# Feature sweeps of a transformer step: three 256-column matmuls into half a PSUM bank instead of a 512- and a 256-column one, with loops written out

**Profile.** How to read it: one execution, slowest core, us unless ns; L and a number is a source line. 1 busy time by engine, 2 the same in 40 slices (tenths; PEclk the granted TensorE clock), 3 DMA queues, 4 the chain that set the end, 5 groups by cost and what they waited for, 6 DMA issues and landing times.

```text
span 2507.5 us, 34322 instructions
## 1 busy us (share of the span) xinstructions
PE 2356.4 (94%) x12179; PEld 1818.1 (73%) x12179; DVE 1492.8 (60%) x2055; ACT 1107.1 (44%) x1529; POOL 85.9 (3%) x139
## 2 busy tenths in 40 slices
PE   5799997989999999999998999897999999999996
PEld 1366765668888887877876777665888888777775
DVE  2444445456555556666767668865655556666665
ACT  0132334334333334555554358733444444555553
POOL 1000000000000000000000011000000000000000
PEclk8799998989999999999999999998999999999998
DMA  9989880765777777666674887687455555766763
GB/s 355 330 299 323 308 316 5 276 227 189 252 251 252 250 251 258 225 250 214 223 251 150 304 285 246 240 284 274 152 189 184 196 186 178 258 220 212 249 218 117
DMA packets 296342, 592.14 MB, mean 236 GB/s; under 512 B 11569, under 2 KB 11825, under 8 KB 296017
## 3 DMA queue, kind: packets, MB, share of 16 engines
q1 hardware_dynamic: 289744, 574.77, 65.5%
q0 software_dynamic: 6528, 16.46, 2.1%
HBM read 587.76 MB, written 3.42 MB: 236 GB/s over the span
## 4 chain that ended last, share of the span: by engine, by line
PE 86%; DMA 5%; DVE 4%; ACT 2%; issue 1%; POOL 1%; DVEq 0%; SPq 0%; ACTq 0%; POOLq 0%
PE bank L539 22%; PE bank L529 15%; PE bank L531 14%; PE bank L530 14%; PE bank L541 11%; PE bank L494 6%; DMA raw<-in_w_ada 3%; PE bank L644 1%; PE bank L556 1%; PE bank L678 1%; DMA raw<-in_w_rec_in 1%; DVE w_lo L1027 1%; DVE x L1154 1%; DMA raw<-in_w_att_in 1%; POOL small L405 0%
## 5 line engine op out<-in xcount | busy, mean ns | idle before, releaser
L1027 DVE TENSOR_TENSOR w_lo<-raw,w_hi 128x1024 fp32r<-128x1024 f32 x712 | 858.0, 1221 | 512.4 <-ACT w_hi L776 511.0
L776 ACT ACTIVATE w_hi<-raw 128x1024 fp32r<-128x1024 f32 x712 | 734.0, 1051 | 725.9 <-DMA raw<-in_w_att_in 217.9
L539 PE MATMUL bank<-xt,w_hi 128*128 128x512 f32 x2560 | 907.5, 399 | 4.0 <-DVE R L1047 2.5
L541 PE MATMUL bank<-xt,w_lo 128*128 128x256 f32 x2560 | 713.4, 279 | 0.0
L529 PE MATMUL bank<-w_hi,xt 128*128 128x512 f32 x1568 | 624.9, 399 | 11.8 <-DVE w_lo L1027 4.1
L531 PE MATMUL bank<-w_hi,xt 128*128 128x512 f32 x1568 | 612.1, 390 | 0.0
L530 PE MATMUL bank<-w_lo,xt 128*128 128x512 f32 x1568 | 611.7, 390 | 0.0
L539 PEld LDWEIGHTS bank<-xt,w_hi 128*128 128x128 f32 x2560 | 480.4, 188 | 159.2 <-issue 31.9
L541 PEld LDWEIGHTS bank<-xt,w_lo 128*128 128x128 f32 x2560 | 481.9, 188 | 0.4
L529 PEld LDWEIGHTS bank<-w_hi,xt 128*128 128x128 f32 x1568 | 294.9, 188 | 150.5 <-issue 66.5
L531 PEld LDWEIGHTS bank<-w_hi,xt 128*128 128x128 f32 x1568 | 295.0, 188 | 63.4
(11 more groups left out here) (171 smaller groups left out, 916.1 us busy)
## 6 DMA issues: line engine op xcount, KB each, us to landing
raw<-in_w_ff SPq DMA_DIRECT2D x256, 1024.0 KB, 5.4
raw<-in_w_ada SPq DMA_DIRECT2D x192, 1024.0 KB, 5.6
raw<-in_w_att_in SPq DMA_DIRECT2D x36, 1024.0 KB, 7.0
raw<-in_w_rec_in SPq DMA_DIRECT2D x32, 1024.0 KB, 7.0
raw<-in_w_att_out SPq DMA_DIRECT2D x16, 1024.0 KB, 7.2
raw<-in_w_rec_out SPq DMA_DIRECT2D x16, 1024.0 KB, 7.2
gain_rows<-in_g_post_mix POOLq DMA_DIRECT2D x8, 256.0 KB, 5.0
gain_rows<-in_g_post_ffn POOLq DMA_DIRECT2D x8, 256.0 KB, 4.1
```

Source lines behind the costliest of these rows:

```text
L539: nc.tensor.matmul(ps[m][:, :], w_hi[:, h, k, m * P:(m + 1) * P], xt[:, c, :], start=(begin and k == 0), stop=False)
L541: mm = nc.tensor.matmul(ps[m][:, 0:NG * T], w_lo[:, h, k, m * P:(m + 1) * P], xt[:, c, 0:NG * T], start=False, stop=(end and k == 1))
L776: nc.scalar.activation(w_hi[:, h % NSPLIT, :, :], raw[:, slot, 2 * q:2 * q + 2, :], ACT.Copy)\
L1027: V.tensor_tensor(w_lo[:, h % NSPLIT, :, :], raw[:, slot, 2 * q:2 * q + 2, :], w_hi[:, h % NSPLIT, :, :].bitcast(fp32), ALU.subtract).then ...
```

**Timings so far.**

| what | value |
|---|---|
| time, median of 3 (lowest to highest) | 2509.57 us (2506.38 to 2511.62) |
| the profiled execution: span | 2507.5 us |
| TensorE matmul busy | 2356.4 us (94%), 12179 matmuls recorded |
| VectorE busy | 1492.8 us (60%) |
| ScalarE busy | 1107.1 us (44%) |
| DMA, share of 16 engines | 65.5% for the weight queue, 236 GB/s over the span |
| feature-sweep matmuls (L539 and L541) | 2560 and 2560; 22% and 11% of the chain |
| granted TensorE clock, 560 to 950 us and 1762 to 2115 us | 1.00 |

**Reference program.**

```python
def ffn(h, w1, w2):
    a = jnp.maximum(h @ w1, 0)
    return (a * a) @ w2

def rec_mixer(h, w_in, cw, cb, ...):
    xr, g = jnp.split(h @ w_in, 2, axis=-1)
    xr = depthwise_conv(xr, cw, cb)
    ...
```

**Patch.** In a feature sweep a lane now owns half a bank: lanes 0 and 1 share one bank, lanes 2 and 3 the next, and successive blocks alternate between banks 0 and 1 and banks 2 and 3. Each of the lane's products is a 256-column matmul into the same 256 columns: `w_hi` with hi, `w_hi` with lo, `w_lo` with hi, so PSUM holds the finished sum. Each matmul carries its own weight load. ScalarE takes the result out of PSUM alone (as ReLU in `ff1`, as a copy elsewhere) and VectorE only squares it in SBUF, in `ff1`; the VectorE add is gone. TensorE waits for the read of the block before the last one, once per bank. `iterations` emits each iteration in turn in place of the hardware loop, on every engine and in every sweep; its callers change only by the missing first argument.

```diff
@@
+        def chunk_bank(s, blk, m):
+
+            at = (m % 2) * NG * T
+            return ps[2 * ((s.feature0 + blk) % 2) + m // 2][:, at:at + NG * T]
+
...
-        def iterations(eng, s, body, before):
-
-            body(s, 0, before)
-            if s.n == 2:
-                body(s, 1, (s, 0))
-            elif s.n > 2:
-                with eng.Fori(1, s.n) as it:
-                    body(s, it, (s, it - 1))
+        def iterations(s, body, before):
+
+            for it in range(s.n):
+                body(s, it, (s, it - 1) if it else before)
             return s, s.n - 1
...
-            def feature_half(s, h, m, hh, begin, end):
-
-
+            def feature_half(s, blk, h, m, hh, begin, end):
+
+
+                o = chunk_bank(s, blk, m)
                 for k in range(2):
                     c = (2 * hh + k) % KC
-                    nc.tensor.matmul(ps[m][:, :], w_hi[:, h, k, m * P:(m + 1) * P], xt[:, c, :],
-                                     start=(begin and k == 0), stop=False)
-                    mm = nc.tensor.matmul(ps[m][:, 0:NG * T], w_lo[:, h, k, m * P:(m + 1) * P],
-                                          xt[:, c, 0:NG * T], start=False, stop=(end and k == 1))
+                    hi, lo = xt[:, c, 0:NG * T], xt[:, c, NG * T:2 * NG * T]
+                    ws = slice(m * P, (m + 1) * P)
+
+                    nc.tensor.matmul(o, w_hi[:, h, k, ws], hi, start=(begin and k == 0 and m % 2 == 0), stop=False,
+                                     skip_group_check=True)
+                    nc.tensor.matmul(o, w_hi[:, h, k, ws], lo, start=False, stop=False, skip_group_check=True)
+                    mm = nc.tensor.matmul(o, w_lo[:, h, k, ws], hi, start=False, stop=(end and k == 1),
+                                          skip_group_check=True)
                 return mm
...
-                    if not (first(blk) and s.feature0 == 0):
-                        pe.wait_ge(chunk_read, 4 * (s.feature0 + blk) - 4 + lane + 1)
+                    if s.feature0 + blk >= 2 and lane % 2 == 0:
+                        pe.wait_ge(chunk_read, 4 * (s.feature0 + blk - 2) + lane + 2)
...
-                if m < 3:
-                    act.wait_ge(chunk_done, 3 * (s.feature0 + blk) + m + 1)
+                if m < 2:
+                    act.wait_ge(chunk_done, 3 * (s.feature0 + blk) + 2)
                 else:
                     act.wait_ge(half_used, s.half0 + (blk + 1) * 2 * s.tiles)
-                dst = hidden[:, bass.ds(4 * (s.col0 + blk) + m, 1), :]
+                dst = hidden[:, 4 * (s.col0 + blk) + m, :]
                 if s.out == "xr":
-                    dst = gel[:, m:m + 1, :]
+                    dst = gel[:, m, :]
                     if m == 0 and not first(blk):
                         act.wait_ge(conv_ready, 4 * blk)
-                nc.scalar.activation(dst, ps[m][:, NG * T:2 * NG * T].rearrange("p (o t) -> p o t", o=1), ACT.Copy)\
-                    .then_inc(lo_copied, 1)
+                nc.scalar.activation(dst, chunk_bank(s, blk, m), ACT.Relu if s.out == "hidden" else ACT.Copy)\
+                    .then_inc(chunk_read, 1)
...
             def feature_out(s, blk, m):
-                n = 4 * (s.feature0 + blk) + m
-                dve.wait_ge(lo_copied, n + 1)
-                dst = hidden[:, bass.ds(4 * (s.col0 + blk) + m, 1), :].rearrange("p o t -> p (o t)")
-                if s.out == "xr":
-                    dst = gel[:, m, :]
-                V.tensor_tensor(dst, ps[m][:, 0:NG * T], dst, ALU.add).then_inc(chunk_read, 1)
+
                 if s.out == "hidden":
-                    dve.wait_ge(chunk_read, n + 1)
-                    V.scalar_tensor_tensor(out=dst, in0=dst, scalar=0.0, in1=dst, op0=ALU.max, op1=ALU.mult)\
-                        .then_inc(hidden_ready, 1)
+                    dve.wait_ge(chunk_read, 4 * (s.feature0 + blk) + m + 1)
+                    dst = hidden[:, 4 * (s.col0 + blk) + m, :]
+                    V.tensor_tensor(dst, dst, dst, ALU.mult).then_inc(hidden_ready, 1)
```

More of the change, by code:

```diff
@@ L219, in hybrid_step @@
         out_read_dve = sem("out_read_dve")
-        lo_copied = sem("lo_copied")
         chunk_read = sem("chunk_read")
@@ L382, in _ @@
             for s in sweeps:
-                iterations(sp, s, tiles, None)
+                iterations(s, tiles, None)
         @block.gpsimd
@@ L429, in _ @@
             load_rpb(0)
-            iterations(pool, S["ada0"], ada_loads, None)
+            iterations(S["ada0"], ada_loads, None)
             rsqrt(1)
-            iterations(pool, S["att_in_a"], ada_loads, None)
+            iterations(S["att_in_a"], ada_loads, None)
             pool.wait_ge(xt_ready, KC // 2)
@@ L437, in _ @@
             pool.dma_start(ctx_v[:, NA:NA + NKV, :], A["cache_b_v"][0, 0]).then_inc(cache_landed, 16)
-            iterations(pool, S["att_in_b"], ada_loads, None)
+            iterations(S["att_in_b"], ada_loads, None)
             pool.wait_ge(out_read_act, NG * QKV_BLOCKS)
@@ L445, in _ @@
             load_rpb(1)
-            iterations(pool, S["att_out_a"], ada_loads, None)
+            iterations(S["att_out_a"], ada_loads, None)
             rsqrt(2)
@@ L449, in _ @@
             pool.wait_ge(stored, 16 * 4)
-            iterations(pool, S["ff1_0"], ada_loads, None)
-            iterations(pool, S["ff2_0"], ada_loads, None)
+            iterations(S["ff1_0"], ada_loads, None)
+            iterations(S["ff2_0"], ada_loads, None)
             rsqrt(4)
             rsqrt(5)
-            iterations(pool, S["rec_in_a"], ada_loads, None)
+            iterations(S["rec_in_a"], ada_loads, None)
             def rg_loads(s, it, before):
@@ L466, in _ @@
             pool.wait_ge(xt_ready, 3 * KC // 2)
-            iterations(pool, S["rec_in_b"], rg_loads, None)
-            iterations(pool, S["rec_out"], ada_loads, None)
+            iterations(S["rec_in_b"], rg_loads, None)
+            iterations(S["rec_out"], ada_loads, None)
             rsqrt(6)
@@ L473, in _ @@
             pool.dma_start(out["new_rg_bwd"].rearrange("a b (n k) -> (a b n) k", k=P), state_rows[KC:2 * KC, :]).then_inc(stored, 16)
-            iterations(pool, S["ff2_1"], ada_loads, None)
+            iterations(S["ff2_1"], ada_loads, None)
             rsqrt(8)
@@ L594, in body @@
                             else:
-                                mm = feature_half(s, h % NSPLIT, lane, hh, hh == 0, False)
+                                mm = feature_half(s, blk, h % NSPLIT, lane, hh, hh == 0, False)
                         mm.then_inc(half_used, 1)
@@ L604, in body @@
                                 else:
-                                    mm = feature_half(s, h % NSPLIT, lane, hh, False, q == 1)
+                                    mm = feature_half(s, blk, h % NSPLIT, lane, hh, False, q == 1)
                                 if lane == lanes - 1:
@@ L723, in _ @@
             pe.wait_ge(sel_ready, 1)
-            last = iterations(pe, S["ada0"], body, None)
+            last = iterations(S["ada0"], body, None)
             ada_end(*last)
             turn_normed(0, 0, 3)
-            last = iterations(pe, S["att_in_a"], body, None)
-            last = iterations(pe, S["att_in_b"], body, last)
+            last = iterations(S["att_in_a"], body, None)
+            last = iterations(S["att_in_b"], body, last)
             ada_end(*last)
@@ L735, in _ @@
                 att_values(i)
-            last = iterations(pe, S["att_out_a"], body, None)
-            last = iterations(pe, S["att_out_b"], body, last)
+            last = iterations(S["att_out_a"], body, None)
+            last = iterations(S["att_out_b"], body, last)
             ada_ahead(S["ff1_0"])
             turn_normed(1, 0, 3)
-            last = iterations(pe, S["ff1_0"], body, None)
-            last = iterations(pe, S["ff2_0"], body, last)
+            last = iterations(S["ff1_0"], body, None)
+            last = iterations(S["ff2_0"], body, last)
             ada_ahead(S["rec_in_a"])
             turn_normed(2, 0, 3)
-            last = iterations(pe, S["rec_in_a"], body, None)
-            last = iterations(pe, S["rec_in_b"], body, last)
+            last = iterations(S["rec_in_a"], body, None)
+            last = iterations(S["rec_in_b"], body, last)
             ada_end(*last)
-            last = iterations(pe, S["rec_out"], body, None)
+            last = iterations(S["rec_out"], body, None)
             pe.wait_ge(scanned, KC)
@@ L752, in _ @@
             turn_normed(3, 0, 3)
-            last = iterations(pe, S["ff1_1"], body, None)
-            last = iterations(pe, S["ff2_1"], body, last)
+            last = iterations(S["ff1_1"], body, None)
+            last = iterations(S["ff2_1"], body, last)
         @block.scalar
@@ L953, in _ @@
             norm(0, "att_in_a", 1)
-            last = iterations(act, S["att_in_a"], body, None)
-            last = iterations(act, S["att_in_b"], body, last)
+            last = iterations(S["att_in_a"], body, None)
```

(43 more changed lines are left out.)

**Effect.** Slower: a run takes 0.59% more time than it did.

The changed kernel takes 2523.74 us (median of 5, 2521.81 to 2527.17) against 2508.43 us before (median of 5, 2504.50 to 2511.62). The ratio is 1.0059, 95% interval 1.0045 to 1.0073: slower by about 0.6%.

What follows compares the result with a forecast made beforehand. The prediction took TensorE's pace to bound the feature sweeps, with time going by columns. From 2510 us it took 5 us for the matmuls and 2 us for drains, giving 2503 us, between 2482 and 2540.

Steps and rivals of the forecast that it cites:

- a load hides behind 256 columns: Feature sweeps: a third weight load stays hidden, so a block takes 0.342 to 0.346 us; 2560 blocks give back about 5 us.
- The other side: Feature sweeps: load and narrow matmul leave no slack, 0.12 us each, 36 us more, about 2546 us; chance of slower 0.30.
- Written-out loops bring nothing: Loops written out should bring about nothing, since TensorE shows no gap between iterations.
- The read-out and the second pair of banks are worth little: VectorE add nearly all off the path, TensorE waits of 2.5 and 1.9 us; 2 us counted for sweep ends and recurrence.

**Why the prediction was wrong.**

**Main cause.** The changed kernel takes 2523.7 us instead of 2508.4 because three 256-column matmuls, each with its own load of 128 stationary columns, start 0.120 us apart, 0.360 us for a weight block, where the 512- and the 256-column matmul took 0.346 us together in the feature sweep ff1_1. With only half of the stationary columns in each matmul the spacing fell to 0.1133 us and the kernel to 2477.6 us; with an eighth of the moving columns taken away and the full load it fell to 0.1117 us and the kernel to 2465.3 us. So neither the load (0.112 us) nor the stream of 256 columns (0.113 us) takes 0.120 us by itself; side by side, at almost the same length, they do.

**The step that failed: a load hides behind 256 columns, so three narrow matmuls cost 3 x 0.114 us.** It took the 0.115 us between a narrow and the following wide matmul, and the 0.113 us of four loads in a row, for two limits of which only the longer counts, and forecast 0.342 to 0.346 us and a gain of 5 us. The triple takes 0.360 us. On 2048 of the 2560 blocks, those of ff1_0 and ff1_1, this cost 22 us. The rows in hand bounded the spacing from below; they did not show two near-equal limits meeting in matmul after matmul. The Trainium skill, page "TensorE: Matmul & The Clock Gate", section "Back-to-back issue gap", states that in a stream of loads and matmuls the spacing is set by both operations; this case's runs agree, with 0.112, 0.113 and 0.120 us.

**The other side was named at its right pace, but not its size.** The prediction's warning was 0.12 us a matmul and 36 us more, 2546 us. The pace came out so; the loss did not. It multiplied 0.014 us by all 2560 blocks, from a pair read in ff1_1. Between the same two starts, ff1_1 grew by 13.5 us (0.0132 us for each of 1024 blocks), but ff1_0 by 8.4 us (0.0082). Some pairs were slower in ff1_0 to begin with: 13 successive pairs there, with nothing between, took 4.60 us, 0.354 us each, so a triple of 0.360 us cost them less. In the rec_in sweeps, where TensorE also waits for other engines, the 512 blocks lost 3.1 us against the kernel with only the loops written out.

**Written-out loops bring nothing: wrong.** The prediction argued from the absence of gaps between iterations in TensorE's stream, but the loops ran on every engine. The loops alone, with the old matmuls, banks and read-out, took 2500.7 us against 2509.2 us, ratio 0.9958 (0.9944 to 0.9973): 8 us of gain, 4.6 us of it in the rec_in stretch, where TensorE's waits for ScalarE, VectorE and a DMA fell from 11.3 to 6.8 us. By the difference, the matmuls, banks and read-out together cost about 1% (2523.7 against 2500.7 us).

**The read-out and the second pair of banks are worth little: right.** TensorE's waits for the VectorE add, 2.5 us ahead of feature matmuls and 1.9 us ahead of the token sweeps, became 0.8 us for ScalarE's read; with only the loops written out they were 1.5 and 1.9 us. VectorE's 67 us of saved work bought no more that these waits show, as VectorE did not set the pace in these sweeps.

**The number.** 2523.7 us lies inside the stated range of 2482 to 2540 us by luck: the matmuls, counted as a gain of 5 us, lost 25 us in the three feature stretches against the kernel with only the loops written out, and the loops, counted as nothing, gave back about 8 us.

**What stays open.** Why 256 columns (0.113 us) beside a full load (0.112 us) give 0.120 us while 224 columns give 0.112 us: the runs show that it takes both, not by what mechanism. Reuse of the `w_hi` load for the second matmul was not tried. Why pairs in ff1_0 at times take 0.354 us, and why the other engines keep TensorE waiting less in rec_in when the loops are written out, were not followed further.

**What to carry to other kernels.**

A matmul carries its weight load with it, and splitting a wide matmul adds a load. Before splitting, compare the time of the moving columns with that of a load in a row of loads; where the two come within a few per cent of each other (here 0.113 and 0.112 us), do not count on the longer of the two. A wide matmul in the stream can absorb the load: the pair of a wide and a narrow one kept 0.346 us in ff1_1, the three narrow ones took 0.360 us. A pace goes into a sum with the stretch that it was read in: the same pair took 0.346 us in one sweep and up to 0.354 us in another. And when a change has a part that seems free, such as written-out loops, time it alone: here it hid 8 of 23 us of loss.

**What the runs showed of the hardware that was not expected.**

- Spacing of fp32r matmuls in ff1_1 at a granted clock of 1.00, by stationary x moving columns: 128 x 256: 0.120 us; 128 x 224 and 128 x 192: 0.112 us; 64 x 256: 0.113 us; 64 x 192: 0.089 us. The step from 224 to 256 columns costs 7%, the step from 192 to 224 nothing.
- A load of 128 columns holds the stream 0.112 us here, although its record lasts 0.19 us. The Trainium skill, page "TensorE: Matmul & The Clock Gate", section "LDWEIGHTS (loading the stationary operand)", puts a load at its columns divided by 1.2, in ns. An estimate from that page's formula is 107 ns for 128 columns; the runs come within 5% of it.
- At 0.120 us the spacing was steady: no start in 3.6 us of ff1_1 was off by more than 0.01 us. The two-matmul stream before took 0.346 us a pair in ff1_1, but 0.354 us over 13 successive pairs in ff1_0.
- Loops written out on every engine gave back 8 us of 2509 us here, although TensorE itself had no gaps between iterations in ff1_1: 4.6 us came from its waits for other engines in rec_in.
